# Shared-KV projections of a two-layer hybrid pair: whole float32 operands in place of three products of halves

## The diff under test

The two phases take the whole float32 scaled residual in the buffer `HX` (which lies where the halves `h_hi` and `h_lo` lie) and the whole chunks; neither the residual nor the weights of these two phases are split. The test for the phases of the first norm goes by the norm's name instead of by `plain`. `raw_low` keeps only the scale for `kv`; the counts of `raw_lo` leave `kv` out.

```diff
-          Phase("kv_k", "act", 4, lead=4, raw=4, raw_of="kv", raw_rhs="H", **seq),
-          Phase("kv_v", "vtok", 4, raw=4, raw_of="kv", raw_rhs="H", **seq),
+          Phase("kv_k", "act", 4, lead=4, raw=4, raw_of="kv", raw_rhs="HX", plain=True, **seq),
+          Phase("kv_v", "vtok", 4, raw=4, raw_of="kv", raw_rhs="HX", plain=True, **seq),
...
-                        if raw and p.plain:
+                        if raw and p.raw_of == "mix0":
...
-                                pe.wait_ge(raw_lo, raw_first[p.raw_of] + k + 1)
+                                if p.plain:
+                                    pe.wait_ge(raw_hi, raw_first[p.raw_of] + k + 1)
+                                else:
+                                    pe.wait_ge(raw_lo, low_first[p.raw_of] + k + 1)
...
-                        first = i == 0 and p.raw and p.kind != "vtok" and not p.plain
+                        first = i == 0 and p.raw and p.kind != "vtok" and p.raw_of != "mix0"
...
-                hi, lo = rhs_of[raw_buf[name]]
+                hi, lo = rhs_of[raw_buf[name]] if name in low_first else (None, None)
                 if k == 0 and name in SHIFT:
                     c = SHIFT[name]
                     g = PCOL[{"ffn0": "norm_ffn", "kv": "kv_norm", "ffn1": "norm_ffn"}[name]] + 8 * (name == "ffn1")
                     stt(SM[:, GS:GS + 8], MOD[:, c + 8:c + 16], 1.0, PV[:, g:g + 8], ALU.add, ALU.mult)\
                         .then_inc(scale_ready, 1)
+                if name not in low_first:
+                    return
+                if k == 0 and name in SHIFT:
                     dve.wait_ge(raw_hi, raw_first[name])
```

More of the change, by code:

```diff
@@ L347, in two_layer_pair @@
                                                "post1", "fpre1", "fpost1"])}
-        raw_first, at = {}, 0
+        raw_first, low_first, at, low_at = {}, {}, 0, 0
         for n in ("ffn0", "kv", "ffn1", "pre0", "fpre0", "pre1", "fpre1"):
@@ L352, in two_layer_pair @@
             at = raw_first[n] + DT8
+            if n != "kv":
+                low_first[n] = low_at + (n in SHIFT or n == "pre0")
+                low_at = low_first[n] + DT8
         split_no = {n: i for i, n in enumerate(["ffn0", "mix1", "ffn1", "pre0", "pre1"])}
```

## What the kernel has to compute

```python
def shared_kv(x, shift, scale, g, w_kv):
    h = modulate(rmsnorm(x, g), shift, scale)     # rmsnorm(x, g) * (1 + scale) + shift
    kv = h @ w_kv                                 # 1024 x 1024: 512 columns of K, 512 of V
    ...

x = x + g_f[:, None, :] * swiglu(h, w_gate, w_up, w_down)   # layer 0, ffn_down0 is its last product
kv = shared_kv(x, kv_mod[:, :D], kv_mod[:, D:], kv_norm, w_kv)
h = modulate(rmsnorm(x, norm_mix[1]), sh_m, sc_m)           # "mix1", input of the q projection
```

## Baseline

| what | value |
|---|---|
| time, median of 3 | 2322.11 us |
| profiled execution: its own time | 2323.92 us |
| profiled execution: span | 2321.9 us |
| TensorE (PE) busy | 2205.2 us (95%) |
| PE weight load (PEld) busy | 2152.4 us (93%) |
| VectorE (DVE) busy | 1567.6 us (68%) |
| ScalarE (ACT) busy | 1171.1 us (50%) |
| chain that ended last | PE 85%, DVE 5%, ACT 4%, DMA 4% |
| window 380 to 412 us (kv_k, kv_v): PE busy, granted clock | 28.22 us of 32.00, 0.85 |

### Profiler output for the unedited kernel

One profiled execution on the slowest core, in us unless ns is written; L12 is line 12 of the kernel. 1 busy time (PEld: TensorE's weight loads), 2 busy tenths in 40 slices (PEclk: granted clock), 3 DMA queues, 4 the chain that ended last, 5 costly groups with the idle time before them and its releaser, 6 DMA issues.

```text
span 2321.9 us, 40748 instructions
## 1 busy us (share of the span) xinstructions
PE 2205.2 (95%) x17014; PEld 2152.4 (93%) x17014; DVE 1567.6 (68%) x2571; ACT 1171.1 (50%) x1930; POOL 23.6 (1%) x32
## 2 busy tenths in 40 slices
PE   4989997989989999999999899999999999998998
PEld 3879897989989999999999899999999999998998
DVE  6867888586559597765556666487778746566763
ACT  2634445554444476535464544444756454555443
POOL 0000000000000000000000100010000000000000
PEclk8999998999999999999999999999999999999999
DMA  9868995256646554454534455545653535344653
GB/s 348 295 231 254 366 388 211 94 197 219 199 143 194 173 192 147 138 162 125 161 116 153 145 173 170 180 150 184 197 168 119 182 110 182 120 153 154 186 178 118
DMA packets 123142, 428.19 MB, mean 184 GB/s; under 512 B 14480, under 2 KB 18768, under 8 KB 122320
## 3 DMA queue, kind: packets, MB, share of 16 engines
q1 hardware_dynamic: 122960, 425.58, 56.2%
HBM read 422.87 MB, written 2.66 MB: 183 GB/s over the span
## 4 chain that ended last, share of the span: by engine, by line
PE 85%; DVE 5%; ACT 4%; DMA 4%; issue 1%; SPq 1%; DVEq 0%; ACTq 0%
PE stream L490 25%; PE stream L492 24%; PE stream L491 24%; PE stream L496 5%; PE side L627 2%; DMA raw<-in_ffn_up 2%; ACT w_hi L858 1%; PE side L620 1%; DMA raw<-in_ffn_down 1%; DVE w_lo L390 1%; DVE mod_raw L1335 1%; PE side L752 1%; DVE mod_raw_first L1335 1%; ACT L1035 1%; DMA mod_raw_first<-in_mod_w 0%
## 5 line engine op out<-in xcount | busy, mean ns | idle before, releaser
L490 PE MATMUL stream<-h_hi,w_hi 128*128 128x272 f32 (+2 forms) x3408 | 987.5, 290 | 28.8 <-DVE x_res L1395 10.0
L492 PE MATMUL stream<-h_hi,w_lo 128*128 128x272 f32 (+2 forms) x3408 | 975.5, 286 | 0.0
L491 PE MATMUL stream<-h_lo,w_hi 128*128 128x272 f32 (+2 forms) x3408 | 973.5, 286 | 0.0
L390 DVE TENSOR_TENSOR w_lo<-raw,w_hi 128x1024 fp32r<-128x1024 f32 (+1 forms) x650 | 781.0, 1207 | 170.4 <-ACT w_hi L858 168.3
L858 ACT CAST w_hi<-raw 128x1024 fp32r<-128x1024 f32 (+1 forms) x650 | 662.3, 1035 | 285.3 <-DMA raw<-in_ffn_down 103.0
L490 PEld LDWEIGHTS stream<-h_hi,w_hi 128*128 128x128 f32 x3408 | 646.1, 190 | 34.8 <-issue 27.8
L492 PEld LDWEIGHTS stream<-h_hi,w_lo 128*128 128x128 f32 x3408 | 646.0, 190 | 0.0
L491 PEld LDWEIGHTS stream<-h_lo,w_hi 128*128 128x128 f32 x3408 | 645.1, 189 | 0.6
L490 PE MATMUL stream<-f_hi,w_hi 128*128 128x256 f32 (+1 forms) x704 | 200.0, 284 | 2.7 <-DVE x_res L1395 2.2
L492 PE MATMUL stream<-f_hi,w_lo 128*128 128x256 f32 (+1 forms) x704 | 199.3, 283 | 0.0
L491 PE MATMUL stream<-f_lo,w_hi 128*128 128x256 f32 (+1 forms) x704 | 198.8, 282 | 0.0
(11 more groups left out here) (319 smaller groups left out, 2869.7 us busy)
## 6 DMA issues: line engine op xcount, KB each, us to landing
raw<-in_ffn_up SPq DMA_DIRECT2D x176, 512.0 KB, 3.7
mod_raw<-in_mod_w SPq DMA_DIRECT2D x96, 512.0 KB, 5.8
raw<-in_ffn_down SPq DMA_DIRECT2D x64, 512.0 KB, 3.8
raw<-in_a_cx SPq DMA_DIRECT2D x32, 512.0 KB, 3.9
raw<-in_up_a SPq DMA_DIRECT2D x32, 512.0 KB, 3.5
raw<-in_up_b SPq DMA_DIRECT2D x32, 512.0 KB, 3.5
raw<-in_up_c SPq DMA_DIRECT2D x32, 512.0 KB, 3.6
raw<-in_b_kq SPq DMA_DIRECT2D x32, 512.0 KB, 3.5
```

Source lines behind the costliest of these rows:

```text
L390: eng.tensor_tensor(w_lo[:, x.slot, 0:x.kb * P], raw[:, x.slot, 0:x.kb * P], w_hi[:, x.slot, 0:x.kb * P].bitcast(F32), ALU.subtract).then_ ...
L490: pe.matmul(ps, w_hi[:, x.slot, W], rhs[0][:, k, off:off + n], start=first, stop=False)
L491: pe.matmul(ps, w_hi[:, x.slot, W], rhs[1][:, k, off:off + n], start=False, stop=False)
L492: return pe.matmul(ps, w_lo[:, x.slot, W], rhs[0][:, k, off:off + n], start=False, stop=last)
```

## Timing with the edit

The kernel needs nearly the same time, 0.41% less.

The changed kernel takes 2313.87 us (median of 6 runs, 2311.89 to 2315.37) against 2322.73 us for the kernel before in 6 runs; the ratio is 0.9959 with a 95% interval of 0.9949 to 0.9969.

The account below looks back on a forecast made before the run. TensorE was taken to bound the kernel, though it waits idle just where the change acts. The terms -9 - 2.5 + 4 - 1.5 were summed to -9 us, or 2313 us, range 2309 to 2318.

Parts of the forecast that it names:

- idle before kv_k: Before kv_k's first product, TensorE's 10.02 us wait for VectorE's last residual update of ffn_down0 falls to about 1: 9 us gained.
- slow start: At kv_k's start, nine blocks and the sum run at the lower clock; short idle should spare this, about 2.5 us gained.
- dearer products: In kv_k and kv_v, 64 blocks take 0.42 us per float32 matmul against 0.36 for three: about 4 us lost.
- work hidden in kv_v: In kv_v, transposes and q's start wait on VectorE; its lighter work hides about 1.5 us of the added TensorE time.
- The other side: Before kv_k, late weights or a held bank keep the idle and low clock: 2329 us; chance of slower 0.06.

## Looking back

### Why the prediction was right in its time, and which of its terms were off

I forecast 2313 us as -9 (idle before kv_k) -2.5 (slow start) +4 (dearer products) -1.5 (work hidden in kv_v); 2313.87 us was measured, 8.9 us below the kernel before.

**The idle: as forecast, and the main cause.** TensorE stood for 10.02 us before kv_k's first product because VectorE's update of the residual, which frees the last PSUM bank, came late; after the change it stands 0.84 us. That is 9.2 us of the gain. It is shown and not only argued: with both halves formed again and the product left as changed, the idle was 10.03 us and the time 2327.12 us. About half of the delay was the exchange between two engines in fixed order that I had described: update (VectorE), square, weight cast, write of the scaled residual (ScalarE), low half (VectorE), next update, about 3 us a tile. The other half I had not seen: the first of the last four updates already came 4.9 us later than after the change (370.73 against 365.84 us), because VectorE first had to subtract kv_k's first chunk, which landed at 365.40 us, and then to form low halves of earlier tiles. The two halves share the cost: over the 2313.87 us of the changed kernel the weights' halves put back alone cost 6.8 us, the residual's low halves alone 6.1 us, both 13.3 us.

**The slow start: right, a little larger.** The first 16 matmul records of kv_k took 3.72 us in the changed kernel and 6.63 us in the kernel with the residual's low halves put back, where 6.59 us of idle came before: 2.9 us. In the kernel before, kv_k's first 24 products and the sum took 6.0 us, where the pace behind them, 0.12 us a product, gives 3.3: 2.7 us, against my 2.5.

**The dearer products: the step that was off.** I put 64 blocks at 0.42 us each against 0.36 for three products, said that the 4 us lost lie all on the path, and took off 1.5 us that lighter VectorE work hides in kv_v: 2.5 us net. The block measured 0.436 us (42 records in 9.15 us, two a block), so the gross price was 4.9 us; 3.0 us of it were hidden, and 1.9 us were left at q's start. Lighter VectorE work was the smaller part of what hid them. The first transposes of kv_v wait for a chain on other engines. In the changed kernel it begins when kv_k's first slot comes free, three blocks before kv_k's end: q's first weights are loaded into that slot, cast and subtracted, and two tiles of q's input written. That took 9.1 us; before, the chain from the same point went over VectorE's epilogues and subtractions and took 9.7 us, so the lighter work is worth 0.6 us. Another 1.4 us are the longer products themselves: TensorE runs 19 blocks, each 0.076 us longer, in a wait that it has anyway. The last 1 us is clock that kv_v no longer loses.

With three products in the same place and no halves formed, the time up to the free slot was 11.1 us instead of 13.3 and the chain took 9.2 us; TensorE waited 2.43 us for it and then ran on at the lower clock (0.58 and 0.77 granted in two stretches). By q's start this trace was 1.8 us ahead of the changed kernel's, by the last load of attn_out's weights 0.3 us. The median time was 2313.49 us, 0.4 us from the changed kernel, but the interval is some 3.5 us to either side, and one of the four runs took 2308.36 us: whether three products without halves would be faster by some 2 us stays open. Where the idle before kv_k remained, the same products cost 3.9 us (1.6 to 6.0). So in these traces the price of an instruction depended on the waits around it.

**The sum.** The single terms, from the traces up to q's first product: -0.4 (end of ffn_down0, which lies up to 2.3 us apart in the six traces), -9.2 idle, -2.7 slow start, +4.9 products, and -3.0 hidden make -10.4 us, which is the difference of the two traces there. The hidden part is 2.05 us of shorter wait for the transposes (2.92 to 0.87) and about 1 us of clock in kv_v, which I had not counted. The products were put 0.9 us too low and the hidden time 1.5 us too low, so the two errors nearly cancel; that the total held so closely is in part luck. These are terms of two single executions, 11.0 us apart, while the medians differ by 8.9 us.

**The other side** (2329 us if the bank or the weights still came late) did not happen: the last two updates wait for TensorE itself. It is what the kernel does when both halves are formed and the float32 product stays: 2327.12 us.

What stays open: why kv_k's first weights land at 365.4 us in one trace and at 367.4 in another; one trace of each kernel does not tell. The idle of an average execution with one half put back is not shown either.

### What to carry to other kernels

When an engine waits at a seam between two stages, write down one turn of the exchange that releases it, across all engines, and see which steps belong to preparing the next stage: dropping such preparation can be worth more than the dearer arithmetic that makes it needless. Look also at what the first turn waits for: here half of the delay stood ahead of it. Test the parts one at a time, and judge them by the times of several runs: here each half alone cost about half of the 13.3 us, while the idle in one trace of each showed two thirds or more of the whole. And price dearer TensorE work against the wait that comes next; if that wait ends at a fixed chain of loads and casts, part of the work may be hidden in it.

### What the runs showed of the hardware

The granted clock also fell after waits of 2 to 3 us: behind 2.43 us of idle in kv_v, in the kernel with three products and no halves, it was 0.58 over the next 3.6 us, behind 2.92 us in the kernel before 0.73 over 5 us. In the kernel with the weights' halves put back q began at a lower clock although the waits just ahead of it were 1.45, 0.91 and 0.82 us, while waits of 0.87, 0.91 and 0.82 us at the same places left the changed kernel at 1.00:

```profile
413.80:420.00 6.20, 6.17 (x39) 6.17 (x40) 1.27 (x2) 1.32 (x2) 0.00 (x0) 0.72 0.20 54
```

The lengths of the waits alone do not settle it, since the kernel before, with waits of 2.92, 0.91 and 0.82 us there, began q at 1.00 (409 to 420 us). Where the clock fell, a wait cost its own length and, behind it, a stretch at the lower level: products of 258 columns started 0.21 us apart there, 0.12 us apart at 1.00. The Trainium skill, "TensorE: Matmul & The Clock Gate", section "What's actually happening", says that the throttled state is the default and that activity releases it; the traces agree, with 0.56 granted in the window behind 10.02 us of idle and 1.00 behind 0.84 us.

A float32 matmul of 258 columns leaves two records 0.218 us apart, 0.436 us together. The Trainium skill, "FP8 and Floating Point Precision", section "TensorE Precision Notes", counts four passes through the array for true FP32; four passes of 258 columns at 2.4 GHz would be 0.43 us, an estimate from that page, and the trace agrees.
